# Feed-forward ends and begins: x updated ahead of two block products, the last squares and their sum in the next stage, first weight sums on VectorE

## The chip, the cores and the metric

One core of a Trainium2 chip runs the whole program in one launch. The metric is the time of an execution on the device in microseconds, as the median of several runs; a profiled execution gives the trace. The engines are TensorE (PE, with its weight loads as PEld), VectorE (DVE), ScalarE (ACT), GpSimd (POOL) and SyncE (SP), which issues the weight transfers. They run side by side and wait for one another only at semaphores.

## The reference

The program computes two blocks one after the other on 256 tokens of width 1024. The first is a layer of four recurrent branches and a mixture of 32 experts; the change doesn't touch it. The second puts 16 further tokens ahead (272 in all) and runs two layers of this shape:

```python
for layer in range(DEPTH_2):                                  # 2
    h = h + 0.5 * swiglu(rms_norm(h, ffn1_norm[layer]), ffn1_w_in[layer], ffn1_w_out[layer])
    hn = rms_norm(h, mix_norm[layer])
    y = even_mixer(hn, ...) if layer % 2 == 0 else odd_mixer(hn, ...)
    h = h + y
    h = h + 0.5 * swiglu(rms_norm(h, ffn2_norm[layer]), ffn2_w_in[layer], ffn2_w_out[layer])
return h[:, N_META:]

def rms_norm(x, gain):   return x * rsqrt(mean(x * x, axis=-1) + 1e-6) * gain
def swiglu(x, w_in, w_out):
    g, u = split(x @ w_in, 2)                                 # 1024 -> 2 x 2816
    return (silu(g) * u) @ w_out                              # 2816 -> 1024
```

All in 32-bit floats. The text calls the four `swiglu` feed-forward 1 to 4, in order of time.

## The kernel before

x lies in SBUF with features on the partitions, as eight tiles (`DT` = 8) of 128 x 272. The program is a row of stages; of these the change touches, in order of time: feed-forward 1 (within `norm_and_swiglu`), the even mixer, its projection (`out_projection`), feed-forwards 2 and 3, the odd mixer, its projection, and feed-forward 4, which handles the last 256 tokens only and stores the result. Every stage is written out by hand for each engine, and each engine works its own list in that order. At a stage's end (`end_stage`) TensorE, ScalarE and VectorE drain and wait for all three before any goes on. Weights come in chunks of 2 MB through a ring of six slots, which SP fills.

**Normalisation across a border.** Each stage that changes x leaves behind the sum of squares for the next one (`RmsOfX`). ScalarE squares tile after tile (`square`); VectorE adds these up in one buffer (`add`); the last square isn't added there but goes straight to TensorE, which sums both over the partitions by two matmuls with a matrix of ones (`gather`, L2437 to L2443), at the very end of the stage. Feed-forward 1 alone does that inside the next stage's own products. In the next stage VectorE multiplies x by the gain (`ffn_x_gained`, `even_aq_ak`, `odd_y`), so that products can start without the root; it computes variance and reciprocal, with ScalarE's square root in between, and results are multiplied by the factor (`x_rms`) afterwards.

**Feed-forward.** Each product of a group of weights is done with seven block products in place of eight (`SevenProducts`): a 2 x 2 split of weights and of tokens, where the left operands are partly sums of weight blocks (`ffn_left_sums`, four per group: `sums`) and the right ones sums of x blocks (`ffn_x_sums`, `right_sums`). TensorE takes the seven in the order of `tensor` (L2526): two on bare weights, three on sums into the upper result, then two for the lower result; a group of four weight tiles needs four weight sums. 22 groups go up, then 16 down in four units of four groups with 4, 4, 2 and 1 pairs of tiles; x is updated at the end of each unit. `scalar` keeps the first product, and `vector` (L2575) on VectorE joins the block products: three additions, a wait for the last product, and the addition of the lower ones. The weight sums are VectorE's, but for the first group (the first two in feed-forward 1), which POOL does (L2670) while VectorE forms the gained x (L2702) and its sums. Later POOL forms sums of the hidden values.

**Mixers.** Both begin with eight-matmul columns (`Columns`). The first two run on the gained x (`vector_early`, L2473) and are multiplied by the factor afterwards; the others need x in normalised form (`even_hn`, `odd_hn`).

## Time and profile before

| What | Value |
|---|---|
| median of 3 runs | 2851.61 us (2848.65 to 2852.39) |
| the profiled execution | 2841.37 us |
| its span | 2839.5 us |
| TensorE busy | 2729.3 us (96%) |
| VectorE busy | 1322.1 us (47%) |
| ScalarE, POOL busy | 384.5 us (14%), 206.3 us (7%) |
| chain that ended last | PE 74%, DMA 18%, DVE 5%, ACT 1% |

The page gives a group of instructions by line, engine and tiles; a line can be a helper's (L348 is every streamed matmul). The part of the span that the change touches begins near 1540 us. DMA's 18% of the chain lie before it, in the experts. Granted clock (PEclk) is the share of TensorE's full 2.4 GHz that it was given: 1.00 or 0.50, or between them where a stretch holds both. Matmuls of 32-bit floats show as two instructions each.

### The profile page before, as it was taken

To read this page: it belongs to the slowest core of one execution; us is meant where nothing else is said; L and a number is where in the kernel's file an instruction comes from. 1 tells how busy PE (TensorE), PEld (TensorE's weight loads), DVE (VectorE), ACT (ScalarE), POOL (GpSimd) and SP (SyncE) were. 2 spreads that over 40 slices of the span, in tenths; PEclk is the share of its full clock that TensorE was granted. 3 is DMA by queue.
4 is the path that set the end of the run, shared out by engine and by line. 5 is a ranking of instruction groups with operands and counts; after the bars stand their busy time and mean duration, and the time that the engine had idled before them with its cause. 6 is when DMAs were issued, how large, how long until landed. Compare 5 with 4: busy or idle time off the path is not lost.

```text
span 2839.5 us, 43110 instructions
## 1 busy us (share of the span) xinstructions
PE 2729.3 (96%) x17867; PEld 1913.9 (67%) x17868; DVE 1322.1 (47%) x2719; ACT 384.5 (14%) x812; POOL 206.3 (7%) x252
## 2 busy tenths in 40 slices
PE   8999999999999999999998999999999999998998
PEld 7967878843332322223235998777699989976998
DVE  2645441232222222222224875452388588645875
ACT  1232420110000000000002000122110010013100
POOL 0000000000000000000001220000022022000220
PEclk9999999999999999999999999999999999998999
DMA  5133234569999999999997444322244444441440
GB/s 213 62 107 119 90 133 154 207 274 429 428 428 428 428 428 428 428 429 428 428 428 325 173 149 170 140 99 90 89 151 176 150 147 153 175 144 60 161 166 16
DMA packets 50126, 655.50 MB, mean 231 GB/s; under 512 B 6016, under 2 KB 8208, under 8 KB 10944
## 3 DMA queue, kind: packets, MB, share of 16 engines
q1 hardware_dynamic: 45696, 642.90, 56.4%
q0 software_dynamic: 3136, 9.48, 1.0%
q8 instruction: 111, 1.82, 0.3%
q10 hardware_dynamic: 1152, 1.05, 0.1%
q14 instruction: 31, 0.25, 0.0%
HBM read 652.36 MB, written 1.05 MB: 230 GB/s over the span
## 4 chain that ended last, share of the span: by engine, by line
PE 74%; DMA 18%; DVE 5%; ACT 1%; issue 1%; PEldq 0%; DVEq 0%; SPq 0%; PEld 0%; ACTq 0%
PE bank L348 63%; DMA weight_ring<-weight_stream 18%; PE bank L1154 2%; PE bank L2127 1%; DVE expert_sigmoid L2276 1%; DVE expert_sigmoid L2275 1%; PE bank L2160 1%; PE bank L2141 1%; DVE ffn_x_gained L2702 1%; PE bank L3289 0%; PE bank L2821 0%; PE bank L3268 0%; PE bank L2149 0%; PE bank L3136 0%; PE bank L1400 0%
## 5 line engine op out<-in xcount | busy, mean ns | idle before, releaser
L348 PE MATMUL bank<-weight_ring,expert_x_slots_t 128*64 128x512 f32 x2048 | 463.9, 598 | 25.4 <-DMA weight_ring<-weight_stream 25.4
L348 PEld LDWEIGHTS bank<-weight_ring,expert_x_slots_t 128*64 128x64 f32 x2048 | 137.2, 136 | 346.0 <-issue 242.5
L348 PE MATMUL bank<-x,first_weight_ring 128*128 128x256 f32 x1376 | 318.3, 387 | 15.9 <-DMA first_weight_ring<-weight_stream 8.2
L348 PEld LDWEIGHTS bank<-x,first_weight_ring 128*128 128x128 f32 x1376 | 262.7, 193 | 59.7 <-issue 19.6
L348 PE MATMUL bank<-weight_ring,expert_hidden_slots_t 128*64 128x512 f32 x1024 | 232.2, 595 | 0.0
L2269 DVE TENSOR_SCALAR expert_gate_part<-bank 128x512 f32<-128x512 f32 x32 | 22.1, 692 | 420.4 <-PE bank L348 420.4
L348 PE MATMUL bank<-ffn_x_sums,ffn_left_sums 128*128 128x136 f32 (+1 forms) x1408 | 191.6, 279 | 1.4 <-DVE ffn_left_sums L2511 1.0
L348 PE MATMUL bank<-ffn_x_gained,ffn_left_sums 128*128 128x136 f32 (+1 forms) x1408 | 191.3, 279 | 0.5 <-DVE ffn_x_gained L2605 0.5
L348 PE MATMUL bank<-ffn_x_gained,weight_ring 128*128 128x136 f32 (+1 forms) x1408 | 182.6, 281 | 8.3 <-DVE ffn_x_gained L2702 4.0
L348 PEld LDWEIGHTS bank<-ffn_x_gained,weight_ring 128*128 128x128 f32 x1408 | 171.1, 192 | 13.4 <-issue 6.0
L348 PEld LDWEIGHTS bank<-ffn_x_sums,ffn_left_sums 128*128 128x128 f32 x1408 | 175.8, 191 | 2.2 <-DVE ffn_left_sums L2511 1.2
L348 PEld LDWEIGHTS bank<-ffn_x_gained,ffn_left_sums 128*128 128x128 f32 x1408 | 175.9, 191 | 0.8 <-DVE ffn_x_gained L2605 0.7
L348 PEld LDWEIGHTS bank<-weight_ring,expert_hidden_slots_t 128*64 128x64 f32 x1024 | 70.4, 136 | 133.5 <-issue 107.6
L348 PE MATMUL bank<-even_hn,weight_ring 128*128 128x272 f32 x624 | 152.4, 399 | 0.0
L348 PEld LDWEIGHTS bank<-even_hn,weight_ring 128*128 128x128 f32 x624 | 117.0, 192 | 28.1 <-issue 2.3
L2511 DVE TENSOR_TENSOR ffn_left_sums<-weight_ring 128x512 f32<-128x512 f32 (+2 forms) x147 | 90.6, 616 | 95.6 <-PE bank L348 93.9
L2573 ACT ACTIVATE ffn_blocks<-bank 128x136 f32<-128x136 f32 (+1 forms) x104 | 29.2, 282 | 711.2 <-PE bank L348 711.2
L2513 DVE TENSOR_TENSOR ffn_left_sums<-weight_ring 128x512 f32<-128x512 f32 (+2 forms) x147 | 102.1, 694 | 0.0
L2515 DVE TENSOR_TENSOR ffn_left_sums<-ffn_left_sums,weight_ring 128x512 f32<-128x512 f32 (+2 forms) x147 | 101.9, 693 | 0.0
L348 PE MATMUL bank<-ffn_h,ffn_left_sums 128*128 128x136 f32 (+1 forms) x704 | 101.7, 278 | 0.0
L2517 DVE TENSOR_TENSOR ffn_left_sums<-weight_ring,ffn_left_sums 128x512 f32<-128x512 f32 (+2 forms) x147 | 97.6, 664 | 5.1
L2275 DVE TENSOR_SCALAR expert_sigmoid<-bank 128x512 f32<-128x512 f32 x32 | 22.1, 692 | 159.2 <-PE bank L348 159.2
(653 smaller groups left out, 3520.1 us busy)
## 6 DMA issues: line engine op xcount, KB each, us to landing
weight_ring<-weight_stream SPq DMA_DIRECT2D x276, 2048.0 KB, 21.4
first_weight_ring<-weight_stream SPq DMA_DIRECT2D x29, 2048.0 KB, 7.7
first_weight_ring<-weight_stream SPq DMA_DIRECT2D x4, 512.0 KB, 11.9
x<-x_t SPq DMA_DIRECT2D x2, 512.0 KB, 7.1
out_t<-x ACTq DMA_DIRECT2D x8, 128.0 KB, 2.0
c_ret_ret_q<-const_ret_q POOLq DMA_DIRECT2D x1, 544.0 KB, 5.1
c_ret_ret_k<-const_ret_k POOLq DMA_DIRECT2D x1, 544.0 KB, 5.8
c_odd_pool_inv<-const_pool_inv POOLq DMA_DIRECT2D x1, 544.0 KB, 3.9
```

The source lines that it names most:

```text
L348: ins = K.nc.tensor.matmul(out, lhsT, rhs, start=start, stop=stop)
L1154: ins = nc.tensor.matmul(out(h), lhsT(h), rhs(h), start=start, stop=stop)
L2127: ins = nc.tensor.matmul(bank[3][rows[g], :], pick[:, b, :], K.x_rows[:, b, g * HW:(g + 1) * HW], start=b == 0, stop=b == 1)
L2141: ins = nc.tensor.matmul(bank[4 + 2 * b + g][:, :], spread_t[rows[g], b * P:(b + 1) * P], ys[rows[g], :], start=True, stop=True)
L2160: ins = nc.tensor.transpose(bank[5][:, j * P:(j + 1) * P], h[:, 0, j * P:(j + 1) * P], eye)
L2275: then(dve.tensor_scalar(h[:, 0, :], bank[1][:, :], 7.0, -7.0, ALU.min, ALU.max))
L2276: dve.scalar_tensor_tensor(out=h[:, 0, :], in0=h[:, 0, :], scalar=1.0, in1=gate[:, 0, :], op0=ALU.add, op1=ALU.mult)\
L2511: eng.tensor_tensor(out=s1, in0=w21, in1=w22, op=ALU.add).then_inc(*done.post())
L2513: eng.tensor_tensor(out=s3, in0=w11, in1=w21, op=ALU.subtract).then_inc(*done.post())
L2515: eng.tensor_tensor(out=s2, in0=s1, in1=w11, op=ALU.subtract).then_inc(*done.post())
L2517: eng.tensor_tensor(out=s4, in0=w12, in1=s2, op=ALU.subtract).then_inc(*done.post())
L2573: act.activation(self.out[:, 5 + u % 2, :], self.K.bank[u % 2 * 3][:, 0:self.H], ACT.Copy).then_inc(*self.first_kept.post())
```

## The change

Four things change.

**x ahead of two products.** In the downward units VectorE takes the three additions that join the upper products (`upper_blocks`), scales all four blocks and adds them to x without waiting for the last two products. Only then it waits for these, multiplies them by half the factor, kept with its two halves of the tokens exchanged (`r_swapped`, two small instructions in each feed-forward), and adds them to the two quarters of x where they belong.

**Last squares and their sum in the next stage.** The squares' buffer gets a third place, which is the factor's own. The last two tiles' squares are one instruction of ScalarE in the next stage (`square_last`), and the sum is three matmuls there: after the fifth of the first group's products in a feed-forward, after the first column in a mixer (in bank 3). In feed-forward 1, whose sum was inside already, it has a third matmul.

**First weight sums.** In feed-forwards 2 to 4 VectorE computes the first group's weight sums, in turn with the sums of x.

**Mixers.** `vector_early` asks for the sum after all eight gained tiles instead of after two.

```diff
     def square(self, act, j, tile=None):
-        if j >= 2:
+        if 2 <= j < DT - 1:
             act.wait_ge(*self.square_used.take())
-        act.activation(self.sq[:, min(j, 1), :], self.K.x[:, j if tile is None else tile, :], ACT.Square).then_inc(*self.squared.post())
+        act.activation(self.sq[:, 2 if j == DT - 1 else min(j, 1), :], self.K.x[:, j if tile is None else tile, :], ACT.Square).then_inc(*self.squared.post())
+    def square_last(self, act):
+        act.wait_ge(*self.square_used.take())
+        act.activation(self.sq[:, 1:3, :], self.K.x[:, self.last_tiles, :], ACT.Square).then_inc(*self.squared.post())
...
-    def gather(self, pe):
+    def gather(self, pe, squares_to_come=1, bank=6):
...
+        pe.wait_ge(*self.added.take(DT - 3))
+        self.K.nc.tensor.matmul(self.K.bank[self.sum_bank][:, 0:T2], ones, self.sq[:, 0, :], start=True, stop=False)
+        pe.wait_ge(self.squared.sem, self.squared.posts + squares_to_come)
+        self.K.nc.tensor.matmul(self.K.bank[self.sum_bank][:, 0:T2], ones, self.sq[:, 1, :], start=False, stop=False)
+        self.K.nc.tensor.matmul(self.K.bank[self.sum_bank][:, 0:T2], ones, self.sq[:, 2, :], start=False, stop=True).then_inc(*self.summed.post())
...
-    def sums(self, eng, g, at, n, done):
+    def sums(self, eng, g, at, n, done, right=None):
         eng.tensor_tensor(out=s1, in0=w21, in1=w22, op=ALU.add).then_inc(*done.post())
         s1_ready = done.posted()
+        if right is not None:
+            x, t, t_ready, first_ready, second_ready = right
...
-        products = SevenProducts(K, st, name, T, 1 if first is None else 2)
+        products = SevenProducts(K, st, name, T, 0 if first is None else 2)
+        r_swapped = sb("_rms_swapped", [P, 2, H])
...
-                                between=(lambda: rms.gather(pe)) if first is not None and g == 1 else None)
+                                between=(lambda: rms.gather(pe, 0 if first is not None else 1)) if g == (first is not None) else None)
...
-            if not last:
-                rms.gather(pe)
...
+                rms.square_last(act)
                 rms.scalar(act)
...
-                dve.wait_ge(*x_half_here.take(few))
+                products.sums(dve, 0, 0, 4, products.left_ready, right=(xg, xt, xt_ready, x_half_here, rms.hn_ready))
...
-                products.vector(dve, FFT + q, FFT + n)
+                products.upper_blocks(dve, FFT + q)
+                both = K.x[:, q:q + DT // 2 + 1:DT // 2, t0:T2]
                 dve.scalar_tensor_tensor(out=s[:, :, :], in0=blocks(), scalar=0.5, in1=r, op0=ALU.mult, op1=ALU.mult).then_inc(*y_scaled.post())
...
+                dve.tensor_tensor(out=both, in0=both, in1=s[:, :, :], op=ALU.add).then_inc(*y_scaled.post())
+                dve.wait_ge(*y_scaled.posted())
+                dve.wait_ge(products.done.sem, products.done.start + FFT + n + 1)
+                dve.tensor_tensor(out=s[:, 0, :].rearrange("p (a t) -> p a t", a=2), in0=products.lower_blocks(FFT + q), in1=r_swapped[:, :, :], op=ALU.mult)\
...
+                for tile, t, half_at in ((q, t0 + H, 0), (q + DT // 2, t0, H)):
+                    piece = K.x[:, tile, t:t + H]
+                    ins = dve.tensor_tensor(out=piece, in0=piece, in1=s[:, 0, half_at:half_at + H], op=ALU.add)
+                ins.then_inc(*x_new.post())
...
 def out_projection(K, name, y, n_in, t0=0, x_ready=None):
...
-        K.rms.gather(pe)
...
-        for j in range(DT):
+        for j in range(DT - 2):
...
 def odd_mixer(K):
...
                 columns.tensor(pe, 7 - j % 2, first=K.rms.hn_ready if j in (0, 2) else None, x=y if j < 2 else None)
+                if j == 0:
+                    K.rms.gather(pe, bank=3)
...
+            K.rms.square_last(act)
             K.rms.scalar(act)
```

The even mixer gets the same lines as the odd one.

How the order of instructions moves is shown at two places. First, VectorE from the last block additions of feed-forward 2 into the begin of feed-forward 3 (the program's names still say `ffn_0` for the one and `ffn_1` for the other). Before:

```order
L2585 TENSOR_TENSOR ffn_0_blocks<-ffn_0_blocks,bank 128x2x136
L2587 TENSOR_TENSOR ffn_0_blocks<-ffn_0_blocks,bank 128x272
L2589 TENSOR_TENSOR ffn_0_blocks<-ffn_0_blocks,bank 128x136
L2592 TENSOR_TENSOR ffn_0_blocks<-ffn_0_blocks,bank 128x272
L2740 SCALAR_TENSOR_TENSOR ffn_0_silu<-ffn_0_blocks,x_rms 128x544
L2742 TENSOR_TENSOR x<-x,ffn_0_silu 128x2x272
L2433 TENSOR_TENSOR x_squares<-x_squares 128x272
L838 UNCONDITIONAL_BRANCH
L2698 UNCONDITIONAL_BRANCH
L2702 TENSOR_SCALAR ffn_1_x_gained<-x,columns_sb 128x272 x4
L2601 TENSOR_TENSOR ffn_1_x_sums<-ffn_1_x_gained 128x544
L2605 TENSOR_TENSOR ffn_1_x_gained<-ffn_1_x_gained 128x4x136
```

The same engine and place after the change:

```order
L2616 TENSOR_TENSOR ffn_0_blocks<-ffn_0_blocks,bank 128x136
L2784 SCALAR_TENSOR_TENSOR ffn_0_silu<-ffn_0_blocks,x_squares_rms 128x544
L2786 TENSOR_TENSOR x<-x,ffn_0_silu 128x2x272
L2789 TENSOR_TENSOR ffn_0_silu<-bank,ffn_0_rms_swapped 128x272
L2794 TENSOR_TENSOR x<-x,ffn_0_silu 128x136 x2
L838 UNCONDITIONAL_BRANCH
L2738 UNCONDITIONAL_BRANCH
L2742 TENSOR_SCALAR ffn_1_x_gained<-x,columns_sb 128x272 x4
L2521 TENSOR_TENSOR ffn_1_left_sums<-weight_ring 128x512
L2527 TENSOR_TENSOR ffn_1_x_sums<-ffn_1_x_gained 128x544
L2529 TENSOR_TENSOR ffn_1_left_sums<-weight_ring 128x512
L2533 TENSOR_TENSOR ffn_1_x_gained<-ffn_1_x_gained 128x4x136
```

The addition of the lower blocks and that of the squares are gone; a multiplication and two additions of half width come behind the update of x; behind the branches the weight sums stand between the x sums (two more pairs follow likewise).

Second, TensorE from the last product of feed-forward 1 into the even mixer (`moe_sum` lends its room to a sum of hidden values). Before:

```order
L348 MATMUL bank<-moe_sum,weight_ring 128x136
L2440 MATMUL bank<-x_squares,c_ones 128x272
L2442 MATMUL bank<-x_squares,c_ones 128x272
L828 UNCONDITIONAL_BRANCH
L3127 UNCONDITIONAL_BRANCH
L348 MATMUL bank<-even_aq_ak,weight_ring 128x272 x16
L348 MATMUL bank<-even_hn,weight_ring 128x272 x24
```

After:

```order
L348 MATMUL bank<-moe_sum,weight_ring 128x136
L828 UNCONDITIONAL_BRANCH
L3178 UNCONDITIONAL_BRANCH
L348 MATMUL bank<-even_aq_ak,weight_ring 128x272 x8
L2451 MATMUL bank<-x_squares_rms,c_ones 128x272
L2453 MATMUL bank<-x_squares_rms,c_ones 128x272
L2454 MATMUL bank<-x_squares_rms,c_ones 128x272
L348 MATMUL bank<-even_aq_ak,weight_ring 128x272 x8
L348 MATMUL bank<-even_hn,weight_ring 128x272 x24
```

The sum of squares moved past the border and behind the first column, with one matmul more.

## Rows read from the trace of the kernel before

**Rows 1.** Waits of TensorE after 2055: line, releaser, total us, times, longest.

```profile
PE bank L2440 <- DVE x_squares L2433: 8.1, 2, 4.1
```

**Rows 2.** Timeline, VectorE, end of feed-forward 2: start, us, engine, line, [idle].

```profile
2272.40 0.44 DVE L2585 TENSOR_TENSOR ffn_blocks<-ffn_blocks,bank 128x272 f32<-128x272 f32 x1 [3.53 <-ACT ffn_blocks L2573]
...
2273.35 0.30 DVE L2589 TENSOR_TENSOR ffn_blocks<-ffn_blocks,bank 128x136 f32<-128x136 f32 x1
2273.78 0.44 DVE L2592 TENSOR_TENSOR ffn_blocks<-ffn_blocks,bank 128x272 f32<-128x272 f32 x1
2274.25 0.72 DVE L2740 SCALAR_TENSOR_TENSOR ffn_silu<-ffn_blocks,x_rms 128x544 f32<-128x544 f32 x1
2275.01 0.72 DVE L2742 TENSOR_TENSOR x<-x,ffn_silu 128x544 f32<-128x544 f32 x1
```

**Rows 3.** Timeline, TensorE, square sums at two borders.

```profile
2276.78 1.09 PE L2440 MATMUL bank<-x_squares,c_ones 128*128 128x272 f32 x2 [4.10 <-DVE x_squares L2433]
2277.66 1.11 PE L2442 MATMUL bank<-x_squares,c_ones 128*128 128x272 f32 x2
...
2501.58 0.72 PE L2440 MATMUL bank<-x_squares,c_ones 128*128 128x272 f32 x2 [4.01 <-DVE x_squares L2433]
```

**Rows 4.** Timeline, VectorE and POOL, begin of feed-forward 3.

```profile
2279.06 5.35 DVE L2702 TENSOR_SCALAR ffn_x_gained<-x,columns_sb 128x272 f32<-128x272 f32 x4 [2.33 <-PEq L830]
...
2279.07 1.27 POOL L2511 TENSOR_TENSOR ffn_left_sums<-weight_ring 128x512 f32<-128x512 f32 x1 [72.74 <-PEq L830]
```

**Rows 5.** Timeline, VectorE, begin of the even mixer.

```profile
1767.33 0.63 DVE L2476 TENSOR_SCALAR even_aq_ak<-x,columns_sb 128x272 f32<-128x272 f32 x2 [2.47 <-PEq L830]
...
1769.85 1.85 DVE L2481 RECIPROCAL x_rms<-x_rms 128x272 f32<-128x272 f32 x1
```

**Rows 6.** Timeline, TensorE, second weight group of feed-forward 3.

```profile
2289.84 2.02 PE L348 MATMUL bank<-ffn_x_gained,weight_ring 128*128 128x136 f32 x16
2291.69 1.09 PE L348 MATMUL bank<-ffn_x_sums,ffn_left_sums 128*128 128x136 f32 x8
```

**Rows 7.** Timeline, VectorE and TensorE, after an inner end of feed-forward 2.

```profile
2243.03 0.68 DVE L2511 TENSOR_TENSOR ffn_left_sums<-weight_ring 128x512 f32<-128x512 f32 x1
...
2245.18 1.09 PE L348 MATMUL bank<-ffn_h_sums,ffn_left_sums 128*128 128x136 f32 x8
```

**Rows 8.** Timeline, VectorE and TensorE, even projection to feed-forward 2.

```profile
2052.55 0.44 DVE L3372 TENSOR_TENSOR x<-x,bank 128x272 f32<-128x272 f32 x1 [2.29 <-PE bank L348]
2054.52 4.21 DVE L2702 TENSOR_SCALAR ffn_x_gained<-x,columns_sb 128x272 f32<-128x272 f32 x4 [1.53 <-PEq L830]
...
2064.94 2.02 PE L348 MATMUL bank<-ffn_x_gained,weight_ring 128*128 128x136 f32 x16
```

**Rows 9.** Timeline, ScalarE, begin of feed-forward 3.

```profile
2279.02 1.76 ACT L2680 ACTIVATE ffn_x_gained<-x,columns_sb 128x272 f32<-128x272 f32 x4 [1.83 <-PEq L830]
```

**Rows 10.** Timeline, VectorE and TensorE, begin of feed-forward 4.

```profile
2618.38 5.36 DVE L2702 TENSOR_SCALAR ffn_x_gained<-x,columns_sb 128x256 f32<-128x256 f32 x4 [1.54 <-PEq L830]
...
2630.60 1.95 PE L348 MATMUL bank<-ffn_x_gained,weight_ring 128*128 128x128 f32 x16
```

**Rows 11.** Stretches of 2 us: busy us (count) by engine, PEclk, DMA, GB/s.

```profile
1764.00:1766.00 2.00, 1.09 (x3) 0.86 (x4) 0.44 (x1) 0.76 (x2) 0.00 (x0) 0.75 0.00 0
...
1770.00:1772.00 2.00, 2.00 (x6) 1.47 (x6) 1.70 (x1) 0.00 (x0) 2.00 (x5) 0.54 0.69 256
...
2624.00:2626.00 2.00, 1.89 (x12) 1.70 (x12) 1.86 (x4) 0.00 (x0) 0.00 (x0) 0.79 0.00 0
```

**Rows 12.** Timeline, TensorE, begins of the even and the odd mixer.

```profile
1767.75 9.60 PE L348 MATMUL bank<-even_aq_ak,weight_ring 128*128 128x272 f32 x32 [0.71 <-DVE even_aq_ak L2476]
1777.19 11.16 PE L348 MATMUL bank<-even_hn,weight_ring 128*128 128x272 f32 x48
...
2504.29 9.96 PE L348 MATMUL bank<-odd_y,weight_ring 128*128 128x272 f32 x32 [1.18 <-DVE odd_y L2476]
2514.09 6.12 PE L348 MATMUL bank<-odd_hn,weight_ring 128*128 128x272 f32 x26
```

More of the change, by code:

```diff
@@ L2414, in __init__ @@
         self.K = K
-        self.sq, self.rstd = (ctx.enter_context(K.nc.sbuf_tensor(n, s, F32)) for n, s in (("x_squares", [P, 2, T2]), ("x_rms", [P, T2])))
+        self.sq = ctx.enter_context(K.nc.sbuf_tensor("x_squares_rms", [P, 3, T2], F32))
+        self.rstd = self.sq[:, 2, :]
         self.squared, self.added, self.summed, self.var, self.root, self.inverse, self.hn_ready = \
@@ L2433, in add @@
         dve.tensor_tensor(out=self.sq[:, 0, :], in0=self.sq[:, 0, :], in1=self.sq[:, 1, :], op=ALU.add).then_inc(*self.added.post())
-        if j == DT - 2:
-            self.new_square.take()
-    def gather(self, pe):
-        pe.wait_ge(*self.added.take(DT - 2))
-        self.K.nc.tensor.matmul(self.K.bank[6][:, 0:T2], self.K.con["ones"][:, :], self.sq[:, 0, :], start=True, stop=False)
-        pe.wait_ge(*self.squared.take(DT))
-        self.K.nc.tensor.matmul(self.K.bank[6][:, 0:T2], self.K.con["ones"][:, :], self.sq[:, 1, :], start=False, stop=True)\
-            .then_inc(*self.summed.post())
+        if j == DT - 3:
+            self.new_square.takes = self.squares_end.pop(0)
+    def gather(self, pe, squares_to_come=1, bank=6):
+        self.sum_bank = bank
+        ones = self.K.con["ones"][:, :]
+        pe.wait_ge(*self.added.take(DT - 3))
[3 more added lines that the diff above has]
+        self.K.nc.tensor.matmul(self.K.bank[self.sum_bank][:, 0:T2], ones, self.sq[:, 2, :], start=False, stop=True).then_inc(*self.summed.post())
     def scalar(self, act):
@@ L2476, in vector_early @@
             dve.tensor_scalar(xg[:, j, :], self.K.x[:, j, :], self.K.col(gain, layer * DT + j), None, ALU.mult).then_inc(*self.hn_ready.post())
-            if j == 1:
-                dve.wait_ge(*self.summed.take())
-                dve.tensor_scalar(self.rstd[:, :], self.K.bank[6][:, 0:T2], 1.0 / D, 1e-6, ALU.mult, ALU.add).then_inc(*self.var.post())
+        dve.wait_ge(*self.summed.take())
+        dve.tensor_scalar(self.rstd[:, :], self.K.bank[self.sum_bank][:, 0:T2], 1.0 / D, 1e-6, ALU.mult, ALU.add).then_inc(*self.var.post())
         dve.wait_ge(*self.root.take())
@@ L2590, in vector, with lower_blocks @@
         dve.wait_ge(*self.chain.posted())
+    def lower_blocks(self, u):
+        return self.K.bank[u % 2 * 3 + 2][:, 0:2 * self.H].rearrange("p (a t) -> p a t", a=2)
+    def vector(self, dve, u, g):
+        c = self.out
+        self.upper_blocks(dve, u)
         dve.wait_ge(self.done.sem, self.done.start + g + 1)
-        dve.tensor_tensor(out=c[:, 1:3, :], in0=c[:, 1:3, :], in1=two(bank[2][:, 0:2 * H]), op=ALU.add).then_inc(*self.free.post())
+        dve.tensor_tensor(out=c[:, 1:3, :], in0=c[:, 1:3, :], in1=self.lower_blocks(u), op=ALU.add).then_inc(*self.free.post())
         dve.wait_ge(*self.free.posted())
@@ L2690, in _ @@
                 products.scalar(act, FFT + q)
-                act.wait_ge(*x_updated.take())
-                for j in (q, q + DT // 2):
-                    if last:
+                if last:
+                    act.wait_ge(*x_updated.take())
+                    for j in (q, q + DT // 2):
                         act.dma_start(K.out[:, j, :], K.x[:, j, META:T2]).then_inc(K.stored, 16)
-                    else:
-                        rms.square(act, 2 * q + (j >= DT // 2), j)
+                elif q < DT // 2 - 1:
+                    act.wait_ge(*x_updated.take())
+                    rms.square(act, 2 * q, q)
+                    rms.square(act, 2 * q + 1, q + DT // 2)
+            if not last:
+                rms.last_tiles = slice(DT // 2 - 1, DT, DT // 2)
+                rms.squares_end.append(rms.squared.posts + 1)
         @block.vector
@@ L2702, in _ @@
                     dve.tensor_scalar(xg[:, j, :], K.x[:, j, t0:T2], K.col(gain, layer * DT + j), None, ALU.mult).then_inc(*rms.hn_ready.post())
-                dve.wait_ge(*x_half_here.take(few))
+                products.sums(dve, 0, 0, 4, products.left_ready, right=(xg, xt, xt_ready, x_half_here, rms.hn_ready))
             else:
                 dve.wait_ge(*hn_here.take(few))
-            right_sums(dve, (xg[:, 0:few, :], xg[:, few:DT, :]), [xt[:, i] for i in range(3)], H, xt_ready,
-                       lambda: dve.wait_ge(*(rms.hn_ready.posted() if first is None else hn_here.take(few))))
-            if write_x is not None:
+                right_sums(dve, (xg[:, 0:few, :], xg[:, few:DT, :]), [xt[:, i] for i in range(3)], H, xt_ready,
+                           lambda: dve.wait_ge(*hn_here.take(few)))
                 write_x(dve)
@@ L2722, in _ @@
                     rms.inverse_root(dve)
+                if q == 0:
+                    for a in range(2):
+                        dve.tensor_scalar(r_swapped[:, a, :], r_halves[:, 1 - a, :], 0.5, None, ALU.mult)
                 dve.tensor_tensor(out=s[:, :, :], in0=blocks(), in1=r, op=ALU.mult).then_inc(*g_scaled.post())
@@ L3481, in _ @@
         def _(act):
+            K.rms.square_last(act)
             K.rms.scalar(act)
```

39 lines of the change are left out of this document (30 added, 9 removed).

## The prediction

> **What bounds the kernel now.** I read the waits of TensorE first. In the feed-forward part it hardly waits: what it loses, it loses where one stage hands over to the next. The largest entry is its wait for the last sum of squares, 8.1 us in two pieces after the second and third feed-forward [rows 1]; the first feed-forward has a third piece like it. So the places to read are the borders. There are five, each one with a normalisation across it: feed-forward 1 to even mixer, even projection to feed-forward 2, feed-forward 2 to 3, feed-forward 3 to odd mixer, odd projection to feed-forward 4. I then read the timelines of VectorE and TensorE at those borders, and last the granted clock in stretches of 2 us. Elsewhere in these stages TensorE runs product after product, so a microsecond saved at a border is a microsecond of the span.
>
> At the end of feed-forward 2, VectorE needs 3.33 us from its first block instruction (2272.40) to the updated x (2275.01 and 0.72) [rows 2]. Then square, add, square and two matmuls follow one another, with TensorE idle for 4.10 us ahead of them, and end at 2277.66 + 1.11 = 2278.77 [rows 3]. The next stage begins 0.29 later, at 2279.06 [rows 4]. From 2272.40 that is 6.66 us.
>
> The next stage begins slowly. Four TENSOR_SCALAR take 5.35 us, 1.34 each [rows 4]; the same operation on the same shape takes 0.31 at the start of the even mixer [rows 5], where POOL has no arithmetic. In the feed-forward POOL computes the first weight sums at that moment, from 2279.07 on [rows 4]. The second weight group starts at 2289.84 [rows 6], 10.78 after the stage's begin. I use this distance for all feed-forward begins.
>
> **Term 1, the ends of feed-forwards 1 to 3.** Squares, their add and both matmuls leave the tail. VectorE's own tail changes: the add of the lower blocks (0.47 to the next start) goes; a multiplication of the lower blocks by the swapped factor (the same shape, 0.47) and two 136-wide adds (0.22 to the second one's start, then 0.30; I price them by the 0.30 row) come [rows 2]. So 3.33 becomes about 3.8: the early update hides nothing at the last end, because the lower products are ready before VectorE gets to them, with one pair of tiles in the last group. With the 0.3 handover, 6.66 becomes 4.05, a gain of 2.6. For the odd mixer's border I take 2.0: the first of its two sums still ran at full clock (0.72 against 1.09 [rows 3]), so less is removed. Sum: 2.6 + 2.6 + 2.0 = 7.2. At the other three ends of each feed-forward VectorE is about 0.45 longer as well; its next weight sums start at 2243.03 and last 0.68, and TensorE wants them at 2245.18 [rows 7], so 1.4 us of slack cover that. Without the cover it would be 12 times 0.45. At the end of feed-forward 4, where nothing is removed, the store starts 0.45 later: -0.45.
>
> **Term 2, the ends of the two projections.** The last x is ready at 2052.55 + 0.44 = 2052.99 and the stage begins at 2054.52 [rows 8], 1.53 later. Without square and sum the handover alone, 0.3, remains: +1.2 each, 2.4.
>
> **Term 3, the begins of feed-forwards 2 to 4.** After the change, counted from the begin: ScalarE's four copies end at 1.76 [rows 9], and TensorE's first product follows them to 2.2, the second, 0.93 long (two in 1.85 from start to start [rows 6]), to 3.1. VectorE: four TENSOR_SCALAR at 0.31, then eight additions in turn at about 0.61 for a weight sum (0.68 long [rows 7], but the next starts before it ends) and 0.64 for an x sum (0.72 long [rows 2], likewise). The pairs that the next products need are complete at 2.5, 3.8, 5.0 and 6.3. TensorE takes products to 4.0, 5.0, then waits a little and is at 6.0. The three matmuls of the square sum come here, 0.46 each at full clock (0.88 start to start at half clock [rows 3]), to 7.4; they cover the last pair. Two more products end at 9.3. VectorE's next job, the inverse root and the second group's sums, then ends its first sum near 11.0, and TensorE wants it at 11.15: no stall, but no slack either; 0 to 0.5 at each begin is its price.
> Begin 2 had 2064.94 - 2054.52 = 10.42 [rows 8]: +1.1. Begin 4 had 2630.60 - 2618.38 = 12.22 [rows 10], because its starved products let the granted clock fall to half at 2625.2 [rows 11]; the 1.8 more are 3.6 us of dense work at half clock: +2.9. Begin 3 had 10.78, and it stands after an idle stretch, so its products now run at half clock at first (next term): 10.7, +0.1. Sum 4.1.
>
> **The clock.** TensorE's granted clock fell from 2.4 to 1.2 GHz at 1765.0, after its 4 us of idleness, and came back at 1771.8: a mean of 0.75 in a stretch of 2 us is half of it at 0.50, and 0.54 leaves 0.16 us at full clock [rows 11]. In the feed-forward that cost nothing before, since TensorE waited for VectorE meanwhile. Now products follow at once, and TensorE's idle stretch is no shorter, about 4.5 us, so I expect the fall at the same three borders. How much dense work then runs at half clock the trace does not show; its bounds are 0 and the 6.8 us of [rows 11]. I take 3.8, near the 3.6 of feed-forward 4, where dense work ran through such a fall. Half of it is lost: 1.9 us, and 1.4 in a feed-forward, whose first product is paced by ScalarE anyway.
> The Trainium skill ("TensorE: Matmul & The Clock Gate", "What's actually happening") says that the slower clock is the default state and that activity releases it. By that rule denser work behind the gap ends the slow stretch sooner than patchy work, and the trace's two lengths, 6.8 and 3.6, agree.
>
> **Term 4, the begins of the mixers.** From the first projection to the first matmul on the normalised x it takes 1777.19 - 1767.75 = 9.44 and 2514.09 - 2504.29 = 9.80 now [rows 12]. Two columns at 3.7 are 7.35; the rest, 2.1 and 2.45, is half clock. After the change the three sums (1.4) stand between the columns, and the first normalised tile needs 0.44 + 0.43 for variance and root with their gaps, 1.85 for the reciprocal [rows 5], an eviction and a multiplication, 3.8 in all from the sums, which lies beside the second column's 3.7. So 3.7 + 1.4 + 3.8 = 8.9, and 10.8 with the half clock's 1.9: -1.35 and -1.0, together -2.35.
>
> **Term 5, feed-forward 1's begin.** A third matmul (0.46) and two small multiplications on VectorE (0.4) in front of the third group's weight sums are added. They lie on different engines and partly beside each other: 0.46 if wholly, 0.9 if not at all; -0.5.
>
> **Sum.** 7.2 - 0.45 + 2.4 + 4.1 - 2.35 - 0.5 = 10.4 us. The 1.8 by which begin 4 exceeds begin 2 is partly a matter of when the clock happened to fall, so I keep 10.0. The profiled execution took 2841.37 (span 2839.5 and 1.9 around it) and becomes 2831.4; the median of the runs shown is 2851.61, 10.2 above it, and these terms do not depend on what makes that difference: 2841.6.
>
> **Rivals.**
> A. The clock does not fall at the three borders, or only briefly. The 1.9 + 1.4 + 1.9 = 5.2 come on top: 15.2 gained, 2836.4. For it: nothing in the trace; against it: an idle stretch as long as the one after which it fell.
> B. The clock takes more. If half clock lasts 6.8 us of dense work after each border, each loses 1.5 more, 4.5; and if it also falls at begins 2 and 4, whose first product still comes at ScalarE's pace, 1.8 each: 10.0 - 8.1 leaves 1.9, 2849.7, no change that can be told. For it: begin 4 did fall now with patchy products; against it: begin 2 did not, and the patches get shorter.
> C. Slower: TENSOR_SCALAR is slow at the begins for a reason of its own and not by POOL. Then its 5.35 stay, the eight additions follow, the third pair is ready near 9.2 instead of 5.0, and the mark moves from 9.3 to 13.4, 4.1 at each of three begins; and TensorE, starved longer, falls to half clock at each of them, 1.8. That is 17.7 against 10.0: 7.7 slower, 2859. It decides from about 0.9 us per TENSOR_SCALAR on. Against it stands the 0.31 of the mixer, and that what differs here is POOL's work.
> D. VectorE becomes the bound. It takes four more additions at each begin and three more short operations at each end. If its additions do not overlap (0.72 each), the third pair is ready at 5.6 and the second group's first sum comes late as well, together 0.9 at each of three begins; and if the twelve inner ends are not covered, 12 times 0.45: 10.0 - 2.7 - 5.4 leaves 1.9, 2849.7. For it: no slack at the second group; against it: the 1.4 us of [rows 7] at the inner ends.
>
> **Chances.** Forecast 0.65 with its own range of 2838 to 2845.5; A 0.13; B 0.10; C 0.04; D 0.08. About 0.2%, 5.7 us, is what a measurement of this kernel can tell from no change. Faster is the forecast and A, 0.78, no change is B and D, 0.18, slower is C, 0.04. The range begins at A's end of the bounds and reaches toward B and D until 2 in 10 are left out: 2836.5 to 2848.5.
>
> **What would show it.** TENSOR_SCALAR at the three begins at about 0.3 each; the second weight group 9.3 (begins 2 and 4) and 9.9 to 11.5 (begin 3) after the begin; next stages beginning about 4 us after the last block chain's start; no square in that tail. The first normalised tile 8.9 to 10.8 after the first column. A TENSOR_SCALAR over 0.9, a waiting TensorE at the second weight group, or half clock over the whole of both columns would prove steps wrong.

## The result, and the profile after

The changed kernel took 2833.36 us (median of 4 runs, 2828.65 to 2835.57) against 2850.13 for the kernel before (4 runs, 2848.55 to 2852.39): a ratio of 0.9938 with a 95% interval of 0.9921 to 0.9956, so 16.8 us faster. The forecast was 10.0 us, 2841.6, with a range of 2836.5 to 2848.5. The direction was right; the time lies 3 us below the range. The profiled execution after is 2835.57 long (span 2833.8).

The waits of TensorE after the change, of the whole span (line, releaser, us in total, times, longest), which answer [rows 1]:

```profile
PE bank L348 <- ACT ffn_x_gained L2714: 7.6, 3, 4.4
PE bank L348 <- DVE odd_y L2487: 4.7, 1, 4.7
PE bank L348 <- DVE even_aq_ak L2487: 4.3, 1, 4.3
```

TensorE no longer waits for squares; it waits no shorter than before (4.3 to 4.7 us, where the waits for squares were 4.0 and 4.1 [rows 3]) at the same three borders, now for the first tiles of the next stage. The first line holds three such waits; its longest, 4.4 us, is the one at feed-forward 3. The border of feed-forward 2 and 3 on VectorE, which answers [rows 2, 4]:

```profile
2274.94 0.44 DVE L2612 TENSOR_TENSOR ffn_blocks<-ffn_blocks,bank 128x272 f32<-128x272 f32 x1 [3.53 <-ACT ffn_blocks L2600]
...
2277.73 0.44 DVE L2789 TENSOR_TENSOR ffn_silu<-bank,ffn_rms_swapped 128x272 f32<-128x272 f32 x1
2278.20 0.51 DVE L2794 TENSOR_TENSOR x<-x,ffn_silu 128x136 f32<-128x136 f32 x2
2279.06 1.17 DVE L2742 TENSOR_SCALAR ffn_x_gained<-x,columns_sb 128x272 f32<-128x272 f32 x4 [0.34 <-DVEq L840]
2280.14 0.68 DVE L2521 TENSOR_TENSOR ffn_left_sums<-weight_ring 128x512 f32<-128x512 f32 x1
2280.76 0.72 DVE L2527 TENSOR_TENSOR ffn_x_sums<-ffn_x_gained 128x544 f32<-128x544 f32 x1
```

From the first block instruction to the next stage's begin it is 4.12 us now (6.66 before). The four TENSOR_SCALAR take 1.17 instead of 5.35. The timeline of TensorE at the same place, which answers [rows 3, 6], with VectorE's begin and TensorE's second weight group of feed-forward 2 ahead of it and of feed-forward 4 behind it, which answer [rows 8, 10]:

```profile
2058.04 1.17 DVE L2742 TENSOR_SCALAR ffn_x_gained<-x,columns_sb 128x272 f32<-128x272 f32 x4 [0.52 <-PEq L830]
...
2067.30 1.90 PE L348 MATMUL bank<-ffn_x_gained,weight_ring 128*128 128x136 f32 x15
...
2279.63 3.96 PE L348 MATMUL bank<-ffn_x_gained,weight_ring 128*128 128x136 f32 x16 [4.42 <-ACT ffn_x_gained L2714]
2283.38 1.64 PE L348 MATMUL bank<-ffn_x_sums,ffn_left_sums 128*128 128x136 f32 x8
...
2286.71 0.62 PE L2451 MATMUL bank<-x_squares_rms,c_ones 128*128 128x272 f32 x2
...
2289.94 1.32 PE L348 MATMUL bank<-ffn_x_gained,weight_ring 128*128 128x136 f32 x10
...
2615.07 1.14 DVE L2742 TENSOR_SCALAR ffn_x_gained<-x,columns_sb 128x256 f32<-128x256 f32 x4 [0.53 <-PEq L830]
...
2624.07 1.95 PE L348 MATMUL bank<-ffn_x_gained,weight_ring 128*128 128x128 f32 x16
```

The second weight group starts 9.26, 10.88 and 9.00 us after the begins of feed-forwards 2, 3 and 4 (10.42, 10.78 and 12.22 before). At feed-forward 3 the first products are slow: 3.96 and 1.64 for groups that take 2.02 and 1.09 at full clock [rows 6]. Two stretches there (us, busy us by engine, PEclk, DMA share, GB/s), as in [rows 11]:

```profile
2278.00:2284.00 6.00, 4.37 (x19) 4.40 (x20) 5.63 (x14) 3.59 (x6) 0.00 (x0) 0.50 0.31 131
2284.00:2290.00 6.00, 6.00 (x46) 5.76 (x45) 2.41 (x4) 0.60 (x2) 0.00 (x0) 0.96 0.00 0
```

The 6 us around the begin ran at half clock, 1.2 GHz. The border to the odd mixer, on TensorE, which answers [rows 12]:

```profile
2502.58 5.62 PE L348 MATMUL bank<-odd_y,weight_ring 128*128 128x272 f32 x16 [4.74 <-DVE odd_y L2487]
...
2513.44 1.84 PE L348 MATMUL bank<-odd_hn,weight_ring 128*128 128x272 f32 x7 [0.19 <-DVE odd_hn L2495]
```

### The profile page after: what moved, and what is told of

Its sections match the earlier page's. It is cut to its first block, busy times and chain, and to the rows that moved or that the text cites. A ratio compares the mean times of both kernels' runs of the same rounds, so it can differ in the third digit from the quotient of the medians.

```text
span 2833.8 us, 43142 instructions
## 1 busy us (share of the span) xinstructions
PE 2726.0 (96%) x17879; PEld 1914.4 (68%) x17880; DVE 1323.7 (47%) x2765; ACT 382.9 (14%) x807; POOL 190.0 (7%) x240
## 4 chain that ended last, share of the span: by engine, by line
PE 76%; DMA 18%; DVE 4%; ACT 1%; issue 1%; DVEq 0%; SPq 0%; PEldq 0%; ACTq 0%
PE bank L348 64%; DMA weight_ring<-weight_stream 17%; PE bank L1154 2%; PE bank L2127 1%; DVE expert_sigmoid L2276 1%; DVE expert_sigmoid L2275 1%; PE bank L2160 1%; PE bank L2141 1%; DMA first_weight_ring<-weight_stream 0%; PE bank L3343 0%; PE bank L2872 0%; PE bank L2149 0%; PE bank L3322 0%; PE bank L716 0%; PE bank L3187 0%
## 5 line engine op out<-in xcount | busy, mean ns | idle before, releaser
L348 PE MATMUL bank<-weight_ring,expert_x_slots_t 128*64 128x512 f32 x2048 | 465.8, 600 | 24.0 <-DMA weight_ring<-weight_stream 23.9
```

The lines of the kernel that those rows point to most:

```text
L348: ins = K.nc.tensor.matmul(out, lhsT, rhs, start=start, stop=stop)
```

## The experiments

All profiles are compared by the same five stretches, each read from the timeline as the distance of two starts: "ahead" is from the first matmul to feed-forward 1's first product; "rest" from there to the end; "borders" the sum of the five border stretches (last product or last update of x, to the next stage's first normalised matmul or second weight group); "even" and "odd" from the first normalised matmul of a mixer to the last update of x in its projection. All in us.

| profile | ahead | rest | borders | even | odd |
|---|---|---|---|---|---|
| before, first | 1534.5 | 1296.8 | 77.6 | 275.4 | 102.3 |
| before, e1 | 1540.0 | 1296.7 | 77.7 | 275.3 | 102.2 |
| before, e11 | 1536.8 | 1297.5 | 78.8 | 275.4 | 101.8 |
| before, e12 | 1543.1 | 1301.3 | 78.7 | 278.6 | 102.2 |
| before, e13 | 1534.7 | 1298.6 | 77.8 | 277.0 | 101.8 |
| after, first | 1541.0 | 1284.8 | 66.5 | 273.7 | 100.7 |
| after, e2 | 1536.4 | 1284.9 | 66.6 | 273.7 | 100.7 |
| after, e10 | 1534.0 | 1286.9 | 68.0 | 275.1 | 100.7 |
| after, e14 | 1546.2 | 1285.0 | 66.3 | 277.1 | 98.1 |
| e3 old ends | 1532.5 | 1283.1 | 66.3 | 273.8 | 100.8 |
| e4 sums on POOL | 1540.6 | 1299.6 | 78.0 | 277.1 | 100.9 |
| e5 before + sums on VectorE | 1543.2 | 1289.4 | 70.0 | 278.6 | 98.9 |
| e6 after + idle matmuls | 1540.7 | 1283.5 | 61.6 | 278.5 | 99.8 |
| e7 old ends + idle matmuls | 1541.6 | 1280.2 | 61.2 | 275.3 | 100.9 |
| e8 e7 + narrow row split | 1542.1 | 1283.8 | 62.6 | 275.0 | 103.3 |
| e9 before + narrow row split | 1534.5 | 1300.1 | 80.3 | 276.0 | 102.3 |

**Both kernels again (e1, e2, e10 to e14).** No edit. Theory 1 says that falls of the clock are chance, theory 2 that the change shortens the mixers too.

> The kernel before, once more, to see how one execution differs from the next. Theory 1 (the clock's falls are chance): the change gained what its borders show, about 10 us net, and the other 7 us of the measured 16.8 come from stretches at half clock and stalls that fall differently in each execution, before the border of feed-forward 1 and inside the mixers. Then this profile has stretches of half clock at other places or of other lengths than the first profile of this kernel (there 3.4 us at 1792, 6.8 at 2571, 6.8 at 2598, 3.4 at 2625), the time from feed-forward 1's last product to the end differs from 1079.0 by up to 4 us, and the part ahead of feed-forward 1 by up to 8. Theory 2 (the change shortens the mixers too): this profile again shows 275.4 us from the even mixer's first normalised matmul to the last x of its projection, within 0.5, and 102.3 for the odd mixer, within 0.5.

> The changed kernel, once more. Theory 1: the borders repeat within 0.3 us where the clock does the same (begins of the second weight group 9.0 to 9.3 after the stage's begin, 10.9 where half clock lies in it), while the mixers' 273.7 and 100.7 move by 1.7 or more when a half-clock stretch falls in or out; the part ahead of feed-forward 1 differs by several us from the first profile's. Theory 2: 273.7 and 100.7 again within 0.5, and the ratio to the kernel before again 0.992 to 0.996 with no overlap of the single times.

> The changed kernel a third time. If falls of the clock behind feed-forward 1 belong to the kernel and not to the execution, 273.7 us in the even mixer, 100.7 in the odd one and 1065.9 to the end come again, while the part ahead of feed-forward 1 moves by several us; with all single times together the median then lies 12 to 14 us under that of the kernel before. Rival: these stretches are chance, and one of the two mixers takes 1.6 us more or less.

e1: 2847.1 median, ratio to the kernel before 0.9995 (0.9978 to 1.0013). e2: 2835.52, ratio 0.9949 (0.9930 to 0.9968); its slowest time, 2841.20, lies above the fastest of the kernel before, 2839.68, where theory 2 had no overlap. e10: 2831.06, ratio 0.9931 (0.9912 to 0.9949). The first two spoke for theory 2: 275.3 and 273.7 came again to 0.1 us. The third refuted it for the even mixer: 275.1 with nothing changed. For the odd mixer 100.7 came a third time (the fourth profile, e14, has 98.1). What stands in the even mixer is this (timeline of TensorE; e2, then e10):

```profile
1790.06 4.12 PE L3197 MATMUL bank<-even_w_iw,even_hn 128*128 128x8 f32 x48
1794.11 3.94 PE L348 MATMUL bank<-even_hn,weight_ring 128*128 128x272 f32 x16
```

```profile
1788.21 4.26 PE L3197 MATMUL bank<-even_w_iw,even_hn 128*128 128x8 f32 x48
1792.41 5.20 PE L348 MATMUL bank<-even_hn,weight_ring 128*128 128x272 f32 x16
```

After the same row of 48 narrow matmuls (8 columns each) the same product takes 3.94 in one execution and 5.20 in the other. The granted clock (PEclk) differs too (stretches as above; e2, then e10):

```profile
1792.00:1800.00 8.00, 8.00 (x60) 6.71 (x60) 2.27 (x8) 0.69 (x2) 0.00 (x0) 1.00 0.00 0
```

```profile
1792.00:1800.00 8.00, 8.00 (x46) 6.27 (x46) 2.67 (x9) 0.69 (x2) 0.00 (x0) 0.81 0.00 0
```

A mean of 0.81 over 8 us is 3.0 us at half clock (twice 0.19 times 8), with TensorE busy for all of it. Each such stretch makes the mixer 1.4 to 1.7 us longer; the executions have none, one, two or three of them. The Trainium skill ("TensorE: Matmul & The Clock Gate", "What's actually happening") says that the point where the clock rises at a kernel's start is run-variable for the same kernel. That start was not looked at here; inside the mixer e2 and e10, one kernel, differ likewise.

Theory 1's other half, the part ahead, needed more profiles:

> The kernel before, for one more profile. If the missing 5 us or more lie behind feed-forward 1's begin, an execution near the median of 2850 takes 1300 us or more from there to the end, where the first profiles took 1296.7. If they lie ahead of it, that stretch stays at 1296.7 within 1.7, and the part ahead (1534.5 and 1540.0 from the first matmul in two profiles) is the longer the slower the execution.

> The kernel before, a further profile, with the same expectation: near the median the part ahead of feed-forward 1 takes 1543 us from the first matmul, if that part makes the difference, and 1540 or less, if it is the rest.

> The kernel before, a further profile, with the same expectation: the total minus the part ahead of feed-forward 1 is the same in all of them within 2 us, if that part makes the scatter.

> The changed kernel, a fourth profile: from feed-forward 1's begin to the end 1284.8 us, or 1.7 or 3 more where half clock falls in at the border and in the even mixer as in its third profile; ahead of it 1534 to 1541, so no longer than the kernel before has there.

Single times: 2844.28, 2854.18, 2843.3 and 2840.94. Ahead of feed-forward 1 both kernels scatter alike, 1534.5 to 1543.1 and 1534.0 to 1546.2. The slowest of either have one wait in common, at the first use of a matmul of the expert stage (e12, then the first profile after):

```profile
PE bank L2149 <- issue: 5.0, 1, 5.0
```

```profile
PE bank L2149 <- issue: 5.0, 1, 5.0
```

It is 5.3 in e14, 1.5 in e1 and 1.7 in e13, so it belongs to the execution. The part ahead also goes with its time at half clock, 10.2 us of it in the shortest of the five before and 23.9 in the longest, 13.7 and 27.3 after; e14's 1546.2 lies above the 1541 that was expected. The expectation that the rest is the same within 2 us failed: 1296.7 to 1301.3 before, where e12 has three short half-clock stretches in the even mixer; 1284.8 to 1286.9 after. The means are 1298.2 (5 profiles) and 1285.4 (4), so 12.8 us of gain behind feed-forward 1's begin; the whole profiled executions differ by 11.3 (means 2846.0 and 2834.7), as the part ahead was 1.6 longer after. By timing alone all runs give a mean of 2849.6 (82 runs, 2839.7 to 2860.7) against 2833.5 (19 runs, 2823.7 to 2841.2), so 16.1.

The 4.8 between 11.3 and 16.1 can be followed by the clock, for the record names the mean granted clock of 78 of the 82 runs and of all 19. With the two levels, 1.00 and 0.50, twice what is missing to 1.00, times the span, is a run's time at half clock:

| us at half clock | before | after |
|---|---|---|
| mean of these runs (78 and 19) | 90.7 | 63.5 |
| mean of the profiled executions (5 and 4) | 84.9 | 67.4 |
| first profile | 71.0 | 68.0 |

Over the 78 runs of the kernel before, 1 us more at half clock goes with 0.51 us more of time (correlation 0.90), over the 19 after with 0.52. So the profiled executions had 5.8 us too little of it before and 3.9 too much after; at 0.5 that is 4.9 us, which covers the 4.8. Where in the other runs it lay is not known, as they left no trace. In the profiles the difference of 17.5 lies at the borders (26.6 against 14.5) and in the mixers (32.8 against 24.7); feed-forward 1 and the part ahead have 3.1 more after. If every us is priced at 0.5, the 27.2 between the kernels are an estimate of 13.6 of the 16.1 us. That is an upper bound: where TensorE waits for another engine anyway, as in part of the old borders, half clock costs less.

The same holds for the mixers. In every profile but e8 and e9, whose edit lies in it, the even mixer takes 273.7 to 273.8 us where 13.7 of them are at half clock, 275.1 to 275.4 with 17.1, 277.0 to 277.1 with 20.5 and 278.5 to 278.6 with 23.9, whichever the kernel; the odd one takes 101.8 to 102.3 with 13.7, 100.7 to 100.9 with 10.2 and 98.1 to 98.9 with 3.4. In the odd mixer one stretch tells the kernels apart, 6.8 us long near 2571 in all five profiles before and 3.4 in all four after (the first of each):

```profile
2568.00:2584.00 16.00, 13.80 (x77) 9.49 (x78) 10.98 (x43) 6.24 (x26) 0.00 (x0) 0.79 0.19 62
```

```profile
2568.00:2584.00 16.00, 14.38 (x94) 10.07 (x96) 12.21 (x46) 6.34 (x25) 0.00 (x0) 0.89 0.33 116
```

Why it is shorter after the change stays open. It does not belong to the odd mixer's instructions: e8, whose only edit against e7 lies in the even mixer, has 6.8 us there again, where e7 has 3.4.

**The parts alone (e3, e4, e5).** e3 takes the early update of x back (in short; the two instructions that form `r_swapped` go too):

```
-products.upper_blocks(dve, FFT + q)
+products.vector(dve, FFT + q, FFT + n)     # adds the lower blocks too
 s = 0.5 * blocks * r;  x += s
-s = lower_blocks * r_swapped;  x[q] += s;  x[q + 4] += s
```

> The changed kernel with the ends of the units as before (lower products added to the blocks first, x updated once), squares and weight sums as in the change. My working: the early update is 0.45 us longer at each of the four last ends, and hides nothing, so this is 0.45 x 4 = 1.8 us faster than the changed kernel: tails of 3.3 us instead of 3.8 at the ends of feed-forwards 1 to 3, and the end of the program 0.45 sooner; the median about 2831.5. Rival: the early update does hide something (the lower products are late at the inner ends, or TensorE waits for the banks that it frees), then this kernel is slower than the changed one by 2 us or more and TensorE shows waits for ffn_blocks or left sums at the inner ends.

Median 2833.21, ratio 0.9944 (0.9925 to 0.9963), not told apart from the changed kernel by its time. In the profile the rest is 1.7 shorter than in the first two profiles after (1283.1 against 1284.8), but 0.8 of it is the half clock in feed-forward 1's begin, which this execution has not. The end of the program is 0.53 sooner, as expected, while the borders are only 0.2 shorter: the tail of feed-forward 2 shrinks by 0.34, and the second weight group behind it comes 0.08 sooner, because the products there run at half clock anyway. So by this one profile the early update costs 0.9, half of my figure, and no wait at an inner end appeared that it would hide.

e4 puts the first weight sums back on POOL (in short):

```
-products = SevenProducts(K, st, name, T, 0 if first is None else 2)
+products = SevenProducts(K, st, name, T, 1 if first is None else 2)
-products.sums(dve, 0, 0, 4, products.left_ready, right=(xg, xt, ...))
+right_sums(dve, (xg[:, 0:few, :], xg[:, few:DT, :]), [xt[:, i] for i in range(3)], H, xt_ready, ...)
```

> The changed kernel with the first weight sums of feed-forwards 2 to 4 back on POOL. My working (term 3, POOL's arithmetic slows VectorE's TENSOR_SCALAR): these take 1.1 to 1.3 us each again at the three begins, and since the squares are no longer in front of the begin, the second weight group stands 11 to 13 us after the begin instead of 9.0 to 10.9: 2 to 3 us lost at each begin, about 7 us in all, median near 2840. Rival (TENSOR_SCALAR is slow for another reason, such as what stands ahead of it): it stays at 0.3 here, and the loss is only that of POOL's own pace, under 2 us at each begin.

Median 2849.15, ratio 1.0002 (0.9986 to 1.0018): the whole gain is gone, twice what I expected. The begin of feed-forward 3 in e4:

```profile
2284.14 1.27 POOL L2521 TENSOR_TENSOR ffn_left_sums<-weight_ring 128x512 f32<-128x512 f32 x1 [70.15 <-DVEq L840]
2284.18 5.30 DVE L2742 TENSOR_SCALAR ffn_x_gained<-x,columns_sb 128x272 f32<-128x272 f32 x4 [0.34 <-DVEq L840]
...
2289.53 0.82 PE L348 MATMUL bank<-ffn_x_gained,weight_ring 128*128 128x136 f32 x2 [0.52 <-DVE ffn_x_gained L2742]
...
2298.04 1.21 PE L348 MATMUL bank<-ffn_x_gained,weight_ring 128*128 128x136 f32 x9
```

Four TENSOR_SCALAR take 5.30 again, each as long as one of POOL's additions (1.26 to 1.33), so the mechanism of term 3 holds and the rival of e4 falls. The Trainium skill ("SBUF — State Buffer", "Who interferes with whom") says that such an operation and one of POOL can exclude one another for a whole instruction; this row agrees. What I had mis-sized is the sequel: the second weight group starts 13.86 us after the begin, where the five profiles of the kernel before have 10.8 to 12.5, with the square sums now in this begin; at feed-forward 4 it is 14.3, against 12.2 to 12.5. The 2.6 saved at the end of the stage are spent again at the next begin. Part of that is the clock: at e4's five borders TensorE stands at half clock for 27.3 us, against 13.7 in three of the four profiles after. Of the 14.2 by which the rest is longer than after (1299.6 against 1285.4), 11.2 lie at the borders and 3.0 in the mixers.

e5 gives the kernel before the weight sums on VectorE and nothing else (the sums with `right`, and the 0 of the diff above):

> The kernel before with one part of the change alone: the first weight sums of feed-forwards 2 to 4 on VectorE, between the sums of x. Theory: these sums carry most of the gain, because POOL's arithmetic slows VectorE at the begins, and the begins lose even the three matmuls of the square sums, which stay at the ends of the stages here: second weight group about 8 us after the begin instead of 10.4, 10.8 and 12.2, so 2.4 + 2.5 + 4 = 9 us, a little less at feed-forward 3, where half clock lies in the begin; from feed-forward 1's last product to the end about 1070 instead of 1079.0. Rival: the parts only work together, and this one alone is worth its term of the prediction, 4.1 us, or less: about 1075.

Median 2840.95, ratio 0.9970 (0.9955 to 0.9985). The begins of feed-forwards 2 to 4 are 7.88, 8.89 and 7.63 long. The borders fall from 78.1 (mean of five) to 70.0, the rest to 1289.4. So this part alone is worth 8 us at the borders; the others without it (e4, 78.0) are worth nothing; with all of them it is 66.8 (mean of four). What the others add, 3 us, they add only where POOL is out of the way. e4 and e5 are one profile each; their times, 2849.15 and 2840.95, say the same.

**The clock at the borders (e6, e7).**

```
             first=starts[n], last=ends[n])
+if not last:
+    idle_products(K, 7, 15)
```

> The changed kernel with 15 matmuls on constants (128x128 each, about 3.6 us together), whose result nobody reads, at the end of TensorE's work in feed-forwards 1 to 3. They lie in its idle stretch of 4.3 to 4.7 us. Theory (the clock at these borders costs 1.9, 1.4 and 1.9 us, as the prediction has it): the granted clock no longer falls there, and from feed-forward 1's last product to the end it takes 1065.9 - 5.2 = about 1060.7; the begins of feed-forward 3 and of the mixers look like feed-forward 2's (second weight group about 9 us after the begin instead of 10.9). Rival: the clock falls anyway, or VectorE is what these begins wait for: under 1 us gained. If the later stretches at half clock (even mixer, odd mixer) depend on what came before them, they will come or go here too, by 1.7 us for each 3.4 us stretch.

> The two edits together: the old ends of the units (one update of x) and the 15 idle matmuls at the ends of feed-forwards 1 to 3. If the early update costs 1.8 and the borders' clock 5.2, this kernel is 7 us faster than the changed one, about 2828.5, and 1059 from feed-forward 1's last product to the end. Rival: only the first, 1.8.

e6: 2834.29, ratio 0.9954 (0.9936 to 0.9973). e7: 2831.79, ratio 0.9936 (0.9918 to 0.9954). The border of feed-forward 3 in e6:

```profile
2277.82 3.51 PE L819 MATMUL bank<-c_eye,c_ones 128*128 128x128 f32 x30
2282.41 2.58 PE L348 MATMUL bank<-ffn_x_gained,weight_ring 128*128 128x136 f32 x16 [1.07 <-ACT ffn_x_gained L2716]
```

The idle stretch is filled and the first products take 2.58 instead of 3.96. Against e2 the three borders are 1.60, 1.68 and 1.68 shorter, 5.0 in all, where the forecast had priced them at 1.9, 1.4 and 1.9. But the even mixer gives 4.8 of it back: 278.5 instead of 273.7, with two stretches at half clock that e2 has not. One is again at the narrow row, 4.3 + 2.6 = 6.9 us at half clock:

```profile
1792.00:1800.00 8.00, 8.00 (x58) 7.16 (x57) 0.97 (x4) 0.40 (x1) 0.00 (x0) 0.73 0.01 2
1800.00:1808.00 8.00, 8.00 (x32) 5.84 (x30) 1.72 (x5) 0.69 (x2) 0.00 (x0) 0.84 0.24 66
```

e7 has only one of them and the shortest rest of all, 1280.2, 4.6 under the first two profiles after; by its time it is not told apart from the changed kernel.

**The narrow row (e8, e9).** Its 48 matmuls stand as 3 times 16 behind columns 3, 4 and 5 (in short; e8 is e7 with this edit, e9 the kernel before with it):

```
 columns.tensor(pe, 7 - j % 2, ...)
+if j >= 2:
+    q0, qn = Q3[j - 2]
+    (16 of the 48 matmuls)
```

> The kernel with the old ends and the 15 idle matmuls, and beside these one edit in the even mixer: its 48 narrow matmuls of the index weights (128x8, 4.1 us in a row), after which the granted clock fell near 1797 in some kernels and not in others, stand in three pieces of 16 behind the third, fourth and fifth column instead of in one row behind the fifth. Theory (the fall follows that narrow row, and whether it comes depends on how the row lies after the border): no half clock between the mixer's first normalised column and 1880; the mixer takes 273.7 us instead of 275.3 from its first normalised matmul to the last x of its projection, and the whole is 1.6 faster, about 1060.2 from feed-forward 1's last product to the end. Rival: the fall has another cause; it comes at the same place, and 275.3 stays.

> The kernel before with that edit alone, the 48 narrow matmuls in three pieces. Theory: the 3.4 us stretch at half clock near 1797, which both profiles of this kernel have, goes, and the even mixer takes 273.7 us as in the changed kernel, where it took 275.3 to 275.4. So that part of the change's gain, 1.65 us, is a fall of the clock that the change moved out of the way without touching the mixer's work. Rival: 275.3 stays, or other stretches come in its place.

e8: 2831.77, ratio 0.9929 (0.9908 to 0.9949). e9: 2848.43, ratio 0.9991 (0.9974 to 1.0008). The fall near 1797 went in both, and little was gained: e9 has new stretches at half clock at 1881 and 2062 (borders 80.3, even 276.0), e8 at 2060 and 2555. Part of the loss is a wait that I had not counted. The narrow row stood late enough for a transfer, and its first piece no longer does (e8):

```profile
1787.15 1.95 PE L3190 MATMUL bank<-even_w_iw,even_hn 128*128 128x8 f32 x16 [0.89 <-DMA c_ret_mask_ret_mask<-const_ret_mask]
```

That the narrow row brings the fall at 1797 fits both kernels. That a fall removed there brings the next one is only argued: they might have come anyway.

## Why the prediction was wrong, step by step

- **Terms 1 and 2.** Forecast 4.05 from the block chain to the next begin, measured 4.12. Each projection's end gained 1.0 (1.53 to 0.52) of 1.2. The end of feed-forward 4 lost 0.53, forecast 0.45 (the term's own rows, 0.22 and 0.30, add up to 0.52). The inner ends stayed covered: the bodies of feed-forwards 2 to 4 grew by 0.2, 0.2 and 0.3.
- **Term 3.** For the start of the second weight group after the begin, 9.3, 9.9 to 11.5 and 9.3 were forecast; 9.26, 10.88 and 9.00 came. Its sum of 4.1 against 4.3 is right, the share it gives to the weight sums is not: alone they are worth 8 at the borders (e5), and terms 1, 2 and 4 without them nothing (e4). The terms were added as if independent, and they are not.
- **Term 4.** The mixers' begins lost 1.26 and 1.06 in the first profile, forecast 1.35 and 1.0; e10 lost 1.4 more at the first of the two.
- **Term 5.** Feed-forward 1 lost 0.4 from its second weight group on, and 0.8 ahead of it in the profiles where half clock lies there, which the kernel before has too (e12, e13).
- **The clock.** It fell at the three borders, and its price of 5.2 was 5.0 (e6). In three of the four profiles it stayed low for 3.4, 6.8 and 3.4 us there, where before it had been 6.8 or more at each. So with products following at once the stretch was shorter at the two mixers and no shorter at feed-forward 3. Rival A's condition did not come, nor D's; B's came at one border of one execution (e10, 6.8 us at the even mixer), where it cost 1.4, B's figure being 1.5. Rival C's world is e4, though by POOL: with TENSOR_SCALAR slow, the second weight group of feed-forward 3 at 13.86 where C had 13.4, and no gain. Its price of 17.7 against the forecast was 14.2 in the rest (1299.6 against 1285.4).
- **The step that failed first** is the sentence that, outside the borders, TensorE runs product after product, "so a microsecond saved at a border is a microsecond of the span". The borders themselves were right. Terms 1 to 4 give, in order of time, 1.25, 2.3, 2.7, 1.0 and 4.1, together 11.35; by the means of five and four profiles they gave 0.97, 2.18, 2.92, 0.87 and 4.33, together 11.3 (78.1 to 66.8). Feed-forward bodies, the last end and feed-forward 1's begin took 1.9, where the forecast had 0.95. And the mixers behind their begins, which I had put at nothing, gave 3.4 (276.3 to 274.9 and 102.1 to 100.1), which is time at half clock. In the odd mixer every profile after is shorter than every one before; in the even mixer it depends on the execution. So the expected 10.0 became 12.8.
- **The step that failed with it**, and that carries the time out of the range, is the total: that the median lies 10.2 above the profiled execution and "these terms do not depend on what makes that difference". What makes it is for the most part time at half clock: 71.0 us in that execution, 90.7 in the mean of the runs, an estimate of 9.9 us at 0.5. After the change it is 63.5. The 10.2 were added as if the changed kernel would keep them, and it did not: it came out 2.0 above the 2831.4 that the forecast has for the profiled execution. Of the 8.2 between 2841.6 and 2833.36, 2.8 are the gain behind feed-forward 1's begin, 2.0 the start (2851.61, where all runs have a mean of 2849.6), and 3.3 the executions without a trace. That the change lowers the time at half clock is shown; why it does so outside the borders is not.
- **The range** was built from the bounds of the terms and gave no width to the executions themselves. Single times of the kernel before reach over 21 us. But 2833.4 is no outlier among the changed kernel's: its 19 runs have a mean of 2833.5.

## What to carry to other kernels

Before adding terms, ask which of them stand in the same begin: moving work into a stage's begin pays only if the engine that paces that begin is free, and here one small edit (sums off POOL) decided whether the others were worth anything. When the profiled execution and the median differ by as much as the forecast gain, first ask what the difference is made of; here the mean granted clock of each run told it. Give the range the scatter of single executions as well as the bounds of the terms. A stretch at half clock saved at one place may be followed by a new one further on (e6), so read the clock behind the place that was changed, too.

## What the runs showed of the hardware

TensorE's granted clock falls to half although the engine is busy without a gap, behind 48 matmuls of 8 columns (8.00 of 8 us busy, clock 0.81 in e10, 1.00 in e2), and whether it does differs between executions of one kernel. Between executions of one kernel, 1 us more at half clock goes with 0.5 us more of time. Fifteen 128x128 matmuls in idle stretches of 4.3 to 4.7 us kept the clock at 2.4 GHz at all three borders (e6). Four TENSOR_SCALAR of 128x272 take 1.17 us with POOL idle (after) and 5.30 beside its additions (e4).
